# Reordering the lead-in matmul steps and shortening the filler ahead of steps 0 and 2

### What does this kernel compute?

```python
shift, scale, gate = split(silu(c) @ w_ada + b_ada, 3)
h = rms_norm(x, norm_w) * (1 + scale) + shift      # [1024, 1024]
proj = h @ w_in                                    # [1024, 2816]
q, k, v, gate_a, u, gate_b = split(proj)
y_a = sliding_window_attention(rope(q), rope(k), v, sinks) * silu(gate_a)
a, g = split(u)
y_b = silu(layer_norm(causal_conv31(a * sigmoid(g)))) * silu(gate_b)
out = x + gate * (concat(y_a, y_b) @ w_out)
```

### Which lines change?

In each lead-in step the four banks first get both products with the rounded x (weights rounded and low), after a wait for `a_h32` alone; then come the next k tile's `ada_cols`, then the wait for `d_hlo` and the four products with x's low part. Before, `ada_cols(k + 1)` stood ahead of the step's products (for k = 1 behind three of the four banks), and all products of a step waited for `d_hlo`. The filler ahead of the transposes goes from two matmuls of 512 columns to one of 512 and one of 256; the filler behind the transposes goes from one of 512 and one of 256 to one of 256; the four of 256 columns in step 2 go, with their wait.

```diff
--- before.py
+++ after.py
@@ -581,28 +581,29 @@
             ada_cols(0)
             keep_busy(pm[:, 2, :], 2)
             ada_cols(1)
-            keep_busy(pm[:, 2, :], 2)
+            keep_busy(pm[:, 2, :], 1)
+            keep_busy(pm[:, 2, 0:256], 1)
             x_transposes(0)
             x_transposes(1)
-            keep_busy(pm[:, 2, :], 1)
             keep_busy(pm[:, 2, 0:256], 1)
 
             early = [(pm[:, 0, :], 1, 0), (pm[:, 1, :], 1, P), (pm[:, 2, :], 0, 0), (ps[:, 0, :], 0, P)]
             for k in range(KT):
                 if 0 < k < KT - 1:
                     x_transposes(k + 1)
-                    if k == 2:
-                        pe.wait_ge(a_ab, 4)
-                        keep_busy(ps[:, 1, 256:512], 4)
-                    if k > 1:
-                        ada_cols(k + 1)
-                pe.wait_ge(d_hlo, k + 1)
+                pe.wait_ge(a_h32, k + 1)
                 if k % 2 == 0:
                     pe.wait_ge(d_wlo, k // 2 + 1)
-                for e, (bank, slot, col) in enumerate(early):
-                    if (k, e) == (1, 3):
-                        ada_cols(2)
-                    last = channel_step(bank, slot, col, 0, k)
+                for bank, slot, col in early:
+                    for part in range(2):
+                        pe.matmul(bank, wts[:, slot + 1, part, k, col:col + P], h[:, 0, k, 0:HALF],
+                                  start=(k == 0 and part == 0), stop=False)
+                if 0 < k < KT - 1:
+                    ada_cols(k + 1)
+                pe.wait_ge(d_hlo, k + 1)
+                for bank, slot, col in early:
+                    last = pe.matmul(bank, wts[:, slot + 1, 0, k, col:col + P], h[:, 1, k, 0:HALF],
+                                     start=False, stop=(k == KT - 1))
                     if k == KT - 1:
                         last.then_inc(p_main, 1)
                 if k == 0:
```

### What did one profiled run look like?

The page is one execution under the profiler, slowest core; times in us unless marked ns, Lnnn a source line. Parts: engine busy times, 40 slices in busy tenths (PEclk is TensorE's granted clock), DMA queues, the critical chain, the costliest instruction groups (busy, mean ns, idle before and its releaser), DMA issues.

```text
span 433.7 us, 5683 instructions
## 1 busy us (share of the span) xinstructions
PE 411.6 (95%) x2018; PEld 323.2 (75%) x2018; DVE 336.4 (78%) x556; ACT 212.5 (49%) x474; POOL 110.5 (25%) x134
## 2 busy tenths in 40 slices
PE   0899997999999998999999999999999999999996
PEld 0478785888888887767866766777777888888886
DVE  1789777699999999999989797799976997222222
ACT  3668777027110147777677979524165785100000
POOL 1400050003330642364414306963031004100000
PEclk9999999999999999999999999999999999999999
DMA  8999656307920000004012466994545058951111
GB/s 272 354 302 345 246 165 220 98 0 187 228 41 2 6 8 7 8 8 146 0 43 55 76 121 125 173 91 87 108 86 110 1 193 236 261 133 50 48 48 50
DMA packets 54326, 51.39 MB, mean 118 GB/s; under 512 B 19271, under 2 KB 49275, under 8 KB 54298
## 3 DMA queue, kind: packets, MB, share of 16 engines
q1 hardware_dynamic: 38256, 41.50, 30.3%
q0 software_dynamic: 15904, 9.44, 16.5%
q10 hardware_dynamic: 138, 0.09, 0.1%
HBM read 46.82 MB, written 4.19 MB: 118 GB/s over the span
## 4 chain that ended last, share of the span: by engine, by line
PE 49%; DVE 30%; issue 4%; ACT 3%; POOL 1%; DMA 1%; DVEq 0%; ACTq 0%
PE pm L571 5%; PE pm L572 5%; PE pm L573 5%; DVE cacc L1301 4%; PE pm L830 4%; PE pm L831 4%; PE pm L829 4%; DVE cacc L1321 3%; DVE z L1321 3%; DVE z L1308 3%; PE tr L831 3%; PE tr L830 3%; PE tr L829 3%; PE ps L698 2%; PE pm L763 2%
## 5 line engine op out<-in xcount | busy, mean ns | idle before, releaser
L571 PE MATMUL pm<-h,wts 128*128 128x512 f32 x224 | 91.9, 410 | 1.2 <-DVE gb L1436 0.7
L572 PE MATMUL pm<-h,wts 128*128 128x512 f32 x224 | 88.2, 394 | 0.0
L573 PE MATMUL pm<-h,wts 128*128 128x512 f32 x224 | 87.9, 393 | 0.0
L571 PEld LDWEIGHTS pm<-h,wts 128*128 128x128 f32 x224 | 42.4, 189 | 16.2 <-issue 5.3
L573 PEld LDWEIGHTS pm<-h,wts 128*128 128x128 f32 x224 | 42.5, 190 | 9.3
L572 PEld LDWEIGHTS pm<-h,wts 128*128 128x128 f32 x224 | 42.5, 190 | 8.6 <-issue 0.7
L905 ACT ACTIVATE wts<-raw 128x1024 fp32r<-128x1024 f32 x30 | 31.2, 1050 | 31.9 <-PE pm L573 17.4
L763 PE MATMUL pm<-wts,h 128*128 128x256 f32 (+1 forms) x128 | 45.9, 359 | 0.2 <-DVE rot L1376 0.2
L765 PE MATMUL pm<-wts,h 128*128 128x256 f32 (+1 forms) x128 | 43.1, 337 | 0.0
L764 PE MATMUL pm<-wts,h 128*128 128x256 f32 (+1 forms) x128 | 43.1, 336 | 0.0
L440 POOL DMA_DIRECT2D wts<-in_w_in x22 | 28.8, 2705 | 51.1 <-ACT wts L907 51.0
(11 more groups left out here) (201 smaller groups left out, 888.7 us busy)
## 6 DMA issues: line engine op xcount, KB each, us to landing
slab<-in_w_ada SPq DMA_DIRECT2D x16, 512.0 KB, 7.8
raw<-in_w_in SPq DMA_DIRECT2D x14, 512.0 KB, 4.8
xs<-in_x SPq DMA_DIRECT2D x8, 512.0 KB, 9.3
raw<-in_w_ada SPq DMA_DIRECT2D x8, 512.0 KB, 4.0
xr<-in_x SPq DMA_DIRECT2D x8, 512.0 KB, 5.5
out<-xr SPq DMA_DIRECT2D x15, 256.0 KB, 2.9
wts<-in_w_in POOLq DMA_DIRECT2D x6, 512.0 KB, 9.6
raw<-in_w_in SPq DMA_DIRECT2D x8, 256.0 KB, 7.6
```

Of the source, the lines that this page charges most:

```text
L571: pe.matmul(out, hi_w, hi_x, start=first, stop=False)
L572: pe.matmul(out, lo_w, hi_x, start=False, stop=False)
L573: return pe.matmul(out, hi_w, lo_x, start=False, stop=last)
```

### How fast was the old version?

| what | value |
|---|---|
| median of 3 runs | 434.4 us (433.32 to 434.66) |
| the profiled execution: its time, its span | 435.5 us, 433.7 us |
| TensorE matmul (PE) busy | 411.6 us, 95% |
| VectorE (DVE) busy | 336.4 us, 78% |
| ScalarE (ACT) busy | 212.5 us, 49% |
| chain that ended last: PE, DVE, ACT | 49%, 30%, 3% of the span |
| 23.2 to 35.0 us: PE, DVE, ACT busy | 11.77, 10.60, 8.12 of 11.80 us |
| 35.0 to 48.6 us: PE, DVE, ACT busy | 12.86, 13.46, 10.03 of 13.60 us |
| 60.0 to 73.0 us: PE, DVE, ACT busy | 10.70, 10.78, 10.35 of 13.00 us |

### Did it help?

The edit cost 0.66% of the run time.

| | before | after |
|---|---|---|
| median | 434.23 us (433.15 to 434.77, 6 runs) | 437.44 us (436.24 to 438.09, 6 runs) |
| ratio, 95% interval | | 1.0066 [1.0039, 1.0094] |
| the profiled execution: its time, its span | 435.5, 433.7 us | 437.55, 435.8 us |

The changed kernel is slower by 0.66%, some 2.9 us by the ratio (the two medians of the table lie 3.2 us apart). From the page of the changed kernel, busy time of each engine: TensorE has 2.2 us less to do than before, since filler went, and yet the span is 2.1 us longer.

A forecast was written before the change was run, and what follows sets the result against it. No engine alone was taken to set the lead-in's pace before; the last chain left through ScalarE, and the change closed a loop. 434.4 + 1.7 = 436.1 us, with 434.4 to 437.6 us to hold it 8 times in 10.

The forecast's parts named there:

- The head gains 1.4 us: Lead-in, before step 1: shorter filler (about 0.5 us) and no low-part wait start step 1's products at 25.6 instead of 27.01 us.
- A turn takes 4.6 us: Lead-in, steps 1 to 7: products, columns, modulation in a loop; six turns 27.6 us, tile 7's modulation 2.3 us later, or 1.7.
- TensorE idles 0.9 us in each step: Lead-in: TensorE idles some 0.9 us in each step, and step 2's removed filler simply becomes waiting.
- Most of the delay reaches the end: Behind the lead-in: normalisation, modulation and convolution follow ScalarE's roundings in order, so 1.7 us is added to 434.4 us.
- The strongest way to the other side: Behind the lead-in: slack absorbs step 7's delay, the head's 1.4 us reach the end, 433.0 us; no separate chance given.

### Why was the prediction right?

The main cause, shown: with the columns of the next k tile (`ada_cols`, small matmuls that give ScalarE the tile's scale and shift) behind the products with the rounded x, the lead-in becomes a loop of products, columns, modulation and next products, and its turn of 4.57 us replaces a pace of 4.0 us a step, at which VectorE was busy 13.46 of 13.60 us. Modulation of tile 7 ended at 52.95 us instead of 50.90, and the time went from 434.23 to 437.44 us. With the columns alone put back ahead of the products from step 2 on, the changed kernel took 434.94 us, 0.9996 [0.9969, 1.0024] of the kernel before: no loss that can be measured. With the columns moved one group further back it took 445.25 us, with turns of 5.5 us where the clock held.

- *The head gains 1.4 us, 0.5 from a quarter of the first filler, the rest because step 0 no longer waits for the low part.* Step 1's products were forecast at 25.6 us instead of 27.01; they started at 25.59. The sum held, its parts did not: a quarter of 2.87 us is 0.7, and with the filler alone shortened step 1 started at 26.23 us, 0.78 earlier, which leaves 0.64 for the low part where the sum implied 0.9. Up to 0.2 us of each of these is variation between executions. That the two errors cancel was in part luck.
- *A turn takes 4.6 us, six of them 27.6, and tile 7's modulation ends 2.3 us later, or 1.7 with shorter turns.* Measured: 4.57 us, 27.41 in all, 2.05 later. The trace of before had every term, but in no single place: 1.95 us of products and 2.66 us from the start of the columns to the end of the modulation, which overlapped there and no longer do. In the changed kernel they measured 1.95 and 2.57 (48.43 to 50.38 to 52.95 us), one behind the other.
- *TensorE idles 0.9 us in each step.* It waited 0.63 to 0.66 us in steps 2 to 6 and 1.07 in step 7. The estimate was on the high side, the sign right: TensorE did 2.2 us less work and finished later.
- *Most of the delay reaches the end, taken as 1.7 us.* This term was too small: all of the delay arrived. It was 2.05 us behind the lead-in, 2.29 where the convolution's input is written (a weight transfer on the way took 4.51 us, not 4.26), 2.05 again at 321 us (the same matmuls start at 320.66 and 322.71), and 2.1 in the profiled spans. The ratio of all runs gives 2.9 (1.7 to 4.1), so 437.44 us lies near the upper end of the range. What exceeds 2.1 us is not in the two profiles, whose mean granted clock is 0.995 in both, and stays open. Executions with a like clock agree on the sign: at 0.999 or 1.000 the changed kernel took 436.24 and 436.43 us and the kernel before 432.54 to 434.15 (ten executions, measured with the experiments), at 0.992 to 0.996 it was 437.32 to 438.09 (four) and 434.74 to 436.32 (nine).
- *The strongest way to the other side: slack absorbs the delay and the head's gain reaches the end, 433.0 us.* It did not happen, and where the head's gain was left standing it did not show either: with the shorter filler alone 433.92 us, 1.0001 [0.9973, 1.0030]; with the columns put back 434.94. In the profile of the latter tile 7 was 1.4 us early (0.5 of it variation ahead of the change), and a transfer of 5.32 us and a stretch at a granted clock of 0.56 took it back by 84 us. Its three executions at a mean clock of 0.999 or 1.000 took 432.24 to 433.36 us, in the median 0.9 us below the ten of the kernel before: a hint of a gain, from too few to show one. Whether a gain below 0.3% remains is open.

The Trainium skill (Perfetto Trace Analysis, section Optimization Strategy) says that the same gap repeating on the engine that should be saturated can mean too little room for the next tile. The trace has such a gap, 0.63 to 0.66 us in five steps running, but not that cause: buffers and banks are those of the kernel before, and putting the columns back removes the loss. The section's other advice, to find the semaphore that ends the gap and the instruction that raises it, is what leads to the loop here.

Not tried: the new order with the old filler. That the filler is harmless rests on its part done alone, and on the changed kernel losing nothing measurable once the columns are back.

### What carries over to other kernels?

Before an instruction is moved behind a group of work on one engine, follow who consumes its result: if that consumer releases the next group, all durations between add up to a turn, and the turn times the number of steps is to be held against the pace of the busiest engine. A step that starts earlier and an engine with less to do gained nothing here, where the turn was longer than that pace. The fix is to put the small producing instruction ahead of the group, so that its consumers run beside the group; here that took the loss away and made no measurable gain over the kernel before.

### What did the runs show of the hardware?

TensorE's granted clock fell out of 1.00 behind short idles. With the columns at the end of each step it idled 1.62 to 1.63 us ahead of steps 2 to 6; behind two of these five equal gaps the granted clock was 0.65 and 0.64 over the next 4.7 to 4.9 us, and behind the other three it stayed at 1.00. Behind the gap of 2.12 us ahead of step 7 it fell a third time, to 0.61 between 61.6 and 66.0 us. Within the falls it was 0.50, the lower of its two levels of 1.2 and 2.4 GHz:

```profile
32.00:33.00 1.00, 1.00 (x4) 0.81 (x3) 1.00 (x4) 0.02 (x1) 0.00 (x0) 0.50 0.97 296
56.50:57.50 1.00, 1.00 (x4) 0.79 (x3) 0.00 (x0) 0.00 (x0) 0.00 (x0) 0.50 0.00 0
62.60:63.60 1.00, 1.00 (x4) 0.81 (x3) 1.00 (x1) 1.00 (x2) 0.00 (x0) 0.50 0.00 0
```

Each of the first two falls made a turn 1.6 us longer. With the columns put back the granted clock was 0.56 between 72 and 75 us, after a stretch (65 to 70 us) in which TensorE was busy 2.44 of 5.00 us. The gaps of 0.63 to 1.07 us of the changed kernel left it at 1.00.

It fell even where TensorE hardly idled. In the kernel before, a row of sixteen one-column matmul records, behind an idle of 0.20 us, was followed by a stretch at 0.50:

```profile
320.66 1.95 PE L789 MATMUL pv<-ones,lnbuf 128*128 128x1 f32 x16 [0.20 <-DVE lnbuf L1465]
```

```profile
324.00:325.00 1.00, 1.00 (x4) 0.75 (x3) 0.00 (x0) 1.00 (x3) 1.00 (x1) 0.50 1.10 162
```

The changed kernel has the same fall (0.83 between 320 and 330 us in both), so it is no part of the difference between the two profiles. Whether those matmuls bring it about was not tried. In the median the kernel before took 433.25 us in its ten executions at a mean clock of 0.999 or 1.000, and 435.35 in its nine at 0.992 to 0.996. That a fall of this kind is what separates the two is a guess; no execution of this kernel at 0.999 or 1.000 was profiled.

The Trainium skill (TensorE: Matmul & The Clock Gate, section A second HAM failure mode: psum-queue depth-cycling) tells of a kernel whose short idles between groups of matmuls made the clock go back and forth. The two falls among five gaps of 1.63 us agree with that, though there the idles came with cycling through PSUM banks and here with waits for ScalarE.
